# Hybrid decoder block on one core: order of the recurrence, the key products and the output weights, and level-5 products on all 128 rows

### What does this kernel compute?

```python
xn = rms_norm(h, norm_mix_w[l])
z = xn @ w_in[l]
rg_x, rg_y, q_raw, k_raw, v_raw, z_gate, b_raw, a_raw, gate_a, gate_b = split_cols(z, IN_SIZES)
xa = causal_depthwise_conv(rg_x, rg_conv_w[l]) + rg_conv_b[l]
ha = rg_lru(xa, ...)            # a, b from gates of xa; h_t = a_t h_(t-1) + mult * (i * x)
ya = (ha * jax.nn.gelu(rg_y)) @ w_branch_rg[l]
qkv = jax.nn.silu(causal_depthwise_conv(jnp.concatenate([q_raw, k_raw, v_raw], axis=-1), gdn_conv_w[l]))
# gated delta rule: for every head and chunk
t_mat = lax.linalg.triangular_solve(eye + a_mat, eye, left_side=True, lower=True, unit_diagonal=True)
...
yb = o.reshape(b_sz, t_len, GDN_VAL_DIM) @ w_branch_gdn[l]
mix = jax.nn.sigmoid(gate_a) * ya + jax.nn.sigmoid(gate_b) * yb
h = h + mix @ w_out[l]
h = h + moe_ffn(rms_norm(h, norm_ffn_w[l]), ...)
return rms_norm(h, norm_final_w)
```

### What was edited?

Four edits. VectorE runs the recurrence right behind the solver, ahead of the first q convolution, and ScalarE takes its square root ahead of the turning of the solved blocks. TensorE puts the products of the last key pair inside the first y projection, after 6 of its 16 matmuls. SyncE loads the weights of the second merge pair before the output weights. The level-5 product that took the first 64 rows and columns of two tiles takes all 128 of both.

```diff
--- before.py
+++ after.py
@@ -498,14 +498,15 @@
             def fill_mix(jj, p):
                 j = 2 * jj + p
                 for i, (src, width) in enumerate(((w_gates, SLOT), (w_br, D), (w_bg, SLOT))):
-                    if isinstance(jj, int):
+                    if isinstance(jj, int) and jj == 0:
                         sp.wait_ge((v_projected, q_projected, z_projected)[i], QKH - 1 + p)
                     else:
                         sp.wait_ge(mix_used[p][i], jj)
                     sp.dma_start(ring[:, S_MIX[p][i], 0:width], one(src[bass.ds(j, 1)])).then_inc(mix_loaded[p][i], 16)
 
-            for p in range(2):
-                fill_mix(0, p)
+            for jj in range(2):
+                for p in range(2):
+                    fill_mix(jj, p)
 
             w_out_v = w_out.rearrange("(i k p) n -> i p k n", k=2, p=P)
             sp.wait_ge(*G_act.past("og", QKH - 1))
@@ -523,7 +524,7 @@
                     src = down_rows[bass.ds(e, 1), k - 4]
                 sp.dma_start(piece(s), one(src)).then_inc(piece_loaded[s], 16)
 
-            with sp.Fori(1, KT // 2) as jj:
+            with sp.Fori(2, KT // 2) as jj:
                 for p in range(2):
                     fill_mix(jj, p)
             for k in range(AHEAD):
@@ -624,11 +625,14 @@
                     pe.wait_ge(*K_act.past("raw", 1))
                 pair(X_BANK[i], S_RGX[i % 2]).then_inc(x_projected, 1)
 
-            def rg_y(i):
-                pe.wait_ge(rgy_loaded[i % 2], 16 * (i // 2 + 1))
-                if i == 0:
-                    pe.wait_ge(*K_act.past("raw", 3))
-                pair(Y_BANK[i], S_RGY[i % 2]).then_inc(y_projected, 1)
+            def rg_y(i, a=0, b=2 * KT):
+                if a == 0:
+                    pe.wait_ge(rgy_loaded[i % 2], 16 * (i // 2 + 1))
+                    if i == 0:
+                        pe.wait_ge(*K_act.past("raw", 3))
+                ins = pair(Y_BANK[i], S_RGY[i % 2], a, b)
+                if b == 2 * KT:
+                    ins.then_inc(y_projected, 1)
 
             def rg_gates(i):
                 pe.wait_ge(rgg_loaded[i % 2], 16 * (i // 2 + 1))
@@ -657,8 +661,9 @@
             keys(3, 0, 16)
             rg_x(0)
             key_products(2)
-            rg_y(0)
+            rg_y(0, 0, 6)
             key_products(3)
+            rg_y(0, 6, 16)
             rg_gates(0)
             for i in range(1, RGB):
                 rg_x(i)
@@ -775,8 +780,8 @@
                     for u in (2 * c, 2 * c + 1):
                         o = (u % 2) * T
                         if lv == 5:
-                            mm(PS[0:HALF, PXA + c, o + P:o + P + LB], XU[0:HALF, par, u, 1, 0:HALF],
-                               P1s[0:HALF, u, 0:LB], start=True, stop=True)
+                            mm(PS[:, PXA + c, o + P:o + P + LB], XU[:, par, u, 1, :], P1s[:, u, 0:LB],
+                               start=True, stop=True)
                             ins = mm(PS[:, PXA + c, o:o + P], P1s[:, u, :], XU[:, par, u, 1, :], start=True, stop=True)
                         else:
                             ins = mm(PS[0:HALF, PXA + c, o:o + HALF], P1h[HALF:P, u, :],
@@ -1143,13 +1148,13 @@
                     act.wait_ge(*G_dve.past("ogt3", r - 1))
                 A(zs.rearrange("p n j c -> p (n j c)"), bank(PJZ), ACT.Tanh, scale=0.5).then_inc(*N_act.ends("tanh_z", r))
 
+            act.wait_ge(*C_dve.past("guard", RGB - 1))
+            A(mrg, mrg, ACT.Sqrt).then_inc(*Ct_act.ends("sqrt"))
             act.wait_ge(*S_dve.past("row1"))
             A(UX[:, 0].rearrange("p x s -> p s x"), UX[:, 1], ACT.Copy).then_inc(*S_act.ends("turned"))
             q_raw(0)
             tanh_q(0)
             square_q(0)
-            act.wait_ge(*C_dve.past("guard", RGB - 1))
-            A(mrg, mrg, ACT.Sqrt).then_inc(*Ct_act.ends("sqrt"))
             v_raw(0)
             tanh_v(0)
 
@@ -1530,9 +1535,9 @@
                 v.scalar_tensor_tensor(cv[:, :, :], thv[:, :, :], 1.0, cv[:, :, :], ALU.add, ALU.mult)\
                     .then_inc(*N.ends("silu_v", r))
 
+            recurrence()
             q_conv(0)
             q_silu(0)
-            recurrence()
             v_conv(0)
             v_silu(0)
```

### What did one profiled run look like?

The page is one execution under the profiler, slowest core; times in us unless marked ns, Lnnn a source line. Parts: engine busy times, 40 slices in busy tenths (PEclk is TensorE's granted clock), DMA queues, the critical chain, the costliest instruction groups (busy, mean ns, idle before and its releaser), DMA issues.

```text
span 1504.7 us, 17388 instructions
## 1 busy us (share of the span) xinstructions
PE 1405.9 (93%) x6798; PEld 736.7 (49%) x6798; DVE 430.2 (29%) x1051; ACT 218.2 (15%) x477; POOL 34.1 (2%) x35
## 2 busy tenths in 40 slices
PE   7999799999799989999999999999999999999997
PEld 6888688888688642333333333333333233332332
DVE  4577544443000132131131131122113112211312
ACT  1443222221000000011011011011101101110111
POOL 0000001100000000000000000000000000000000
PEclk9999899999899979999999999999999999999999
DMA  7460422421645537999999999999999999999993
GB/s 268 148 224 33 178 98 77 145 74 71 253 167 232 230 133 300 425 429 428 429 427 430 427 430 427 430 427 429 428 429 427 429 428 429 428 428 429 428 429 135
DMA packets 58047, 474.63 MB, mean 315 GB/s; under 512 B 17968, under 2 KB 22464, under 8 KB 28192
## 3 DMA queue, kind: packets, MB, share of 16 engines
q1 hardware_dynamic: 57008, 472.37, 75.8%
q10 hardware_dynamic: 1008, 1.84, 0.4%
HBM read 471.55 MB, written 2.64 MB: 315 GB/s over the span
## 4 chain that ended last, share of the span: by engine, by line
PE 55%; DMA 38%; DVE 4%; ACT 1%; issue 1%; SPq 0%; POOLq 0%; POOL 0%; DVEq 0%; ACTq 0%
DMA ring<-moe_gu 37%; PE PS L974 16%; PE PS L587 12%; PE PS L996 5%; PE PS L728 3%; PE PS L693 3%; PE PS L683 2%; PE PS L880 2%; PE PS L911 1%; PE PS L706 1%; PE PS L948 1%; PE PS L780 1%; DMA ring<-w_gates 1%; PE PS L917 1%; PE PS L642 1%
## 5 line engine op out<-in xcount | busy, mean ns | idle before, releaser
L974 PE MATMUL PS<-ring,cqk 128*64 128x512 f32 x1536 | 346.0, 598 | 40.9 <-DMA ring<-moe_gu 25.3
L974 PEld LDWEIGHTS PS<-ring,cqk 128*64 128x64 f32 x1536 | 105.1, 137 | 278.2 <-issue 220.6
L996 PE MATMUL PS<-ring,cv 128*64 128x512 f32 x1024 | 226.8, 595 | 0.0
L1784 DVE TENSOR_SCALAR og<-PS 128x512 f32<-128x512 f32 x32 | 22.1, 691 | 699.3 <-PE PS L974 699.3
L587 PE MATMUL PS<-xnT,ring 128*128 128x256 f32 x896 | 211.7, 389 | 8.3 <-DMA ring<-w_gates 8.3
L587 PEld LDWEIGHTS PS<-xnT,ring 128*128 128x128 f32 x896 | 170.2, 195 | 31.7 <-DMA ring<-w_gates 8.7
L996 PEld LDWEIGHTS PS<-ring,cv 128*64 128x64 f32 x1024 | 70.7, 137 | 135.1 <-issue 127.9
L974 PE MATMUL PS<-heads,cqk 128*64 128x512 f32 x512 | 116.9, 598 | 11.1 <-ACT og L1241 11.1
L1231 ACT ACTIVATE thv<-og 128x512 f32<-128x512 f32 x32 | 20.2, 630 | 549.8 <-DVE og L1784 549.8
L1772 DVE TENSOR_TENSOR h<-h,PS 128x512 f32<-128x512 f32 x132 | 81.8, 682 | 8.1 <-PE PS L948 8.1
L974 PEld LDWEIGHTS PS<-heads,cqk 128*64 128x64 f32 x512 | 33.9, 136 | 93.1 <-issue 67.8
(11 more groups left out here) (245 smaller groups left out, 1104.3 us busy)
## 6 DMA issues: line engine op xcount, KB each, us to landing
ring<-moe_gu SPq DMA_DIRECT2D x96, 2048.0 KB, 23.9
ring<-moe_down SPq DMA_DIRECT2D x64, 2048.0 KB, 21.7
heads<-moe_gu SPq DMA_DIRECT2D x32, 2048.0 KB, 22.5
ring<-w_gdn SPq DMA_DIRECT2D x20, 1024.0 KB, 6.7
ring<-w_rg SPq DMA_DIRECT2D x8, 1024.0 KB, 10.2
ring<-w_gates SPq DMA_DIRECT2D x8, 1024.0 KB, 4.9
ring<-w_bg SPq DMA_DIRECT2D x8, 1024.0 KB, 5.2
ring<-w_gdn SPq DMA_DIRECT2D x8, 512.0 KB, 4.5
```

The source lines that it names most:

```text
L974: ins = mm(PS[half * CAP:(half + 1) * CAP, bank_, :], lhsT, rhs, start=(k == 0), stop=(k == KT - 1))
L996: ins = mm(PS[half * CAP:(half + 1) * CAP, DN, :], hidT[:, f % 4, f // 4, :], piece(s)[:, (f % 4) * D + half * 512:(f % 4) * D + (half + 1 ...
L1784: v.tensor_scalar(eg_, bank(0), LIMIT, None, ALU.min).then_inc(*S.ends("g", it))
```

### How long did it take before?

| | before |
|---|---|
| time, median of 3 | 1506.55 us (1506.14 to 1508.85) |
| profiled execution, its own time | 1506.57 us |
| its span | 1504.7 us |
| mean granted TensorE clock | 0.979 |
| PE busy | 1405.9 us (93%) |
| DVE busy | 430.2 us (29%) |
| ACT busy | 218.2 us (15%) |
| chain that ended last | PE 55%, DMA 38%, DVE 4%, ACT 1%, issue 1% |
| DMA, mean over the span | 315 GB/s |

### What did the forecast say?

TensorE was taken to set the pace up to the experts, whose weight stream starts earlier by what it gains. Terms of 10.9 + 4.0 + 3.8 + 6.7 = 25.4 us gave 1481.1 us, range 1474 to 1490.

### Did it help?

The kernel now needs 1.8% less time.

The changed kernel takes 1479.24 us (median of 4, 1478.63 to 1481.42) against 1507.57 us (median of 4): a ratio of 0.9815, 95% interval 0.9803 to 0.9827. Its profiled execution took 1478.63 us, with a span of 1476.8 us against 1504.7, 27.9 us less.

What follows compares the result with a forecast made beforehand.

Steps and rivals of the forecast that it cites:

- merge weights loaded ahead of the output weights: At the second merge pair: TensorE's 8.3 us wait and 2.6 us of slow matmuls behind it both go, 10.9 us.
- level-5 product on the full array: In the level-5 systems: two products take at most 0.44 us instead of 0.65, 6.7 us over 8 head pairs.
- key products inside the y projection: At the second gate block: the 2.5 us wait ends and 16 matmuls lose 1.5 us of slow start, 4.0 us.
- recurrence and its square root: Ahead of the first v: recurrence behind the solver uses 3.7 us of idle time, taking 3.8 off TensorE's 9.8 us wait.

### Why was the prediction right?

The prediction was 1481.1 us (1474 to 1490) for a measured 1479.24, down from 1507.57. It said that TensorE sets the pace up to the experts and that their weights' stream begins earlier by what TensorE gains. Both hold. It then summed four terms to 25.4 us, one of them credited to the wrong half of its edit. With each edit undone alone, the stretch that holds it grew by (level 5: 5.6 us over seven of the eight head pairs, put up to eight):

| term | predicted us | measured us |
|---|---|---|
| merge weights loaded ahead of the output weights | 10.9 | 11.1 |
| level-5 product on the full array | 6.7 | 6.4 |
| key products inside the y projection | 4.0 | 4.9 |
| recurrence and its square root | 3.8 | 3.5 |
| sum | 25.4 | 25.9 |

The spans of the two profiled executions differ by 27.9 us, so 2.0 us lie beyond the four terms. The largest part, 2.25 us between the output projection and the first expert, lies where no edit touches the code (the last paragraph of this section); the prediction had no term for it.

**Main cause: the load order.** In SyncE's order the second merge pair's gate weights stood behind 4 MB of output weights that are needed some 106 us later (508.77 against 402.59 us in the old timeline). These in turn waited for the last head pair's output, so SyncE stood 37.0 us at that wait with the gate weights' load behind it. From the old kernel's list of SyncE's waits, its chain that ended last, and its PE views by windows:

```profile
SPq L513 <- ACT og L1185: 37.0, 1, 37.0
```

```profile
390.20 12.35 DMA ring<-w_gates
```

```profile
402.00:412.00 10.00, 9.41 (x32) 7.91 (x33) 0.00 (x0) 0.00 (x0) 0.00 (x0) 0.72 0.87 359
```

The load was issued at 390.20 us and landed 12.35 us later, behind the 4 MB. In the changed kernel SyncE issued it at 347.24 us, 32 us before TensorE needed it. How much of the old wait was the late issue and how much the 4 MB in front, no run separates. TensorE waited 8.32 us, and came back at a lower clock: the next 32 matmuls took 9.65 us against 7.07, at a granted clock of 0.72 over those 10 us (1.0 is 2.4 GHz; it changes between that and 1.2 GHz) against 1.00 later. In the changed kernel both are gone. With that one edit undone, a wait of 8.21 us and 9.82 us for the 32 matmuls came back, and the stretch took 11.1 us longer. The later place of the output weights costs nothing: TensorE does not wait for them.

**The gain passes through the experts undiminished.** From the first expert product to the end the kernel took 937.67 us before and 937.55 after, and 937.3 to 937.8 in five of six variants, though the start moved by up to 28 us. The sixth, with 940.35 us, had a slightly lower clock there (0.99). SyncE's waits in the changed kernel show what releases the first slots of the stream, TensorE's products of the merge (L698) and of the output projection (L885):

```profile
SPq L536 <- PE PS L698: 32.0, 2, 16.9
SPq L536 <- PE PS L885: 26.1, 2, 19.7
```

So the stream moves with these stages. In the changed kernel's chain that ended last, TensorE leads through the first experts, to 780 us, and the weight loads do from there on. The part that is bound by DMA took none of the gain, because its start was TensorE's to set.

**Level 5.** The prediction priced the new pair of products at no more than 0.44 us from a product of 256 columns, against 0.65 us; measured is 0.45. It named a change of tile shape as the cost. A variant with all 128 rows but only 64 columns kept the full 0.65 us, so it is the change in columns that costs here. The Trainium skill, TensorEngine Tiling (Array Packing), section Key Properties, has it that changing the tiling mode, not just the tile, drains the engine. The traces agree that such a change costs, 0.20 us for each of 32 systems (8 head pairs with 4 each), with more work in the faster form; the drain itself they do not show.

**Key products.** VectorE's systems began at 65.11 instead of 69.70 us, 4.6 us earlier, and TensorE's wait of 2.46 us at the second gate block ended. With the key products put back alone, the stretch to the end of that block took 4.9 us more. The term was 0.9 us too small: the prediction took 1.5 us for the slow block, by the ratio of other matmuls (which gives 1.4), where the trace shows 5.38 against 3.62 us, 1.8, and it left out 0.7 us from the first gate block on. That block started 0.45 us earlier, and from its start to the second block another 0.24 us went. Ahead of it TensorE had stood 0.40 us; by the code it waited there for VectorE's work on the key products' sums, while the profile names no releaser.

**Recurrence: right sum, wrong credit.** The prediction had the recurrence "started behind the solver" win the 3.8 us. With the recurrence put back behind q and only the square root left early, TensorE reached the first v products 62.66 us after the second gate block; with both moved it was 62.92, and before 66.42. So the whole 3.5 us, and 0.26 more, is the square root's, as one execution shows it in a stretch that repeats within 0.12 us: it used to stand on ScalarE between q and the recurrence with a table load, 3.74 us of idle VectorE. Its new place hides it behind the solver's last rows. The recurrence's own move trades one wait of TensorE (6.03 us) for two (2.15 and 3.35) and runs its scans into GpSimd's work. That the term came out at nearly its size is luck in this: the idle 3.74 us could be had without moving the recurrence.

**What the sum did not hold: the granted clock.** The stretch from the output projection to the first expert fell from 58.26 to 56.01 us, though no edit touches its code. Views of that stretch by windows, before and then after (window; length; busy us and instructions of PE, PEld, DVE, ACT, POOL; granted clock; DMA share; GB/s):

```profile
508.80:567.00 58.20, 48.01 (x145) 25.00 (x143) 18.41 (x58) 4.40 (x9) 1.11 (x2) 0.80 0.45 169
```

```profile
483.20:539.20 56.00, 45.79 (x145) 24.12 (x144) 18.34 (x57) 4.40 (x9) 1.11 (x2) 0.86 0.48 176
```

The kernel with the key products put back had in it:

```profile
487.90:549.10 61.20, 50.94 (x147) 25.86 (x146) 18.49 (x58) 4.40 (x9) 1.12 (x2) 0.77 0.43 161
```

The work is the same and the clock is 0.80, 0.86 and 0.77. The length took one of three values, near 56.0, 58.3 and 61.1 us, and did not go with any one edit: with the new load order kept, all three occurred. Whether the edits together make the short value likelier is open. None of the twelve executions of the old kernel was shorter than 1505.99 us, where 56.0 us in this stretch would have given some 1504.3 (an estimate, its profiled execution less 2.25 us), while three of the four of the changed kernel, the profiled one with 56.01 us among them, lie within 0.7 us. Why one execution gets one value and not another was not isolated. The Trainium skill, TensorE: Matmul & The Clock Gate, Part 1: The HAM clock gate, says that the number of slow matmuls varies from run to run of one kernel. The times here fit that, with four executions of one kernel from 1485.05 to 1492.99 us, but only one of them was traced, so the number itself is not shown.

### What carries over to other kernels?

In a queue that issues loads in one order, sort by when the consumer needs the data, and put no wait for a late event ahead of a load whose slot is free: 4 MB and their wait of 37 us ahead of 1 MB cost 8.3 us of TensorE's waiting and 2.6 us of slow matmuls behind it. Price a wait of TensorE with the slow stretch after it, from rows at either clock. When an edit moves two things, undo each: here the one that gives it its name was worth -0.3 us, and the square root beside it 3.8.

### What was not expected of the hardware?

- A 64-column product between 128-column ones costs 0.20 us more a pair than the same product with all 128 columns, whether it has 64 or 128 rows. In the narrow form its weight load is shorter, 0.13 for 0.19 us, and still the pair is slower.
- VectorE and GpSimd slowed each other when both combined two SBUF tensors: GpSimd's product of masks took 3.40 us beside the recurrence and 1.28 us alone, the longest scan 1.65 us for 0.69. VectorE's first product of the recurrence, which began 0.02 us before GpSimd's, kept its 2.29 us; the scan behind it is what lost time. The Trainium skill, SBUF — State Buffer, section Who interferes with whom, states that a VectorE instruction with two SBUF inputs contends with a GpSimd instruction that reads SBUF; these rows agree.
- Stretches of 63 to 220 us with the same code repeated within 0.12 us from kernel to kernel, while the 56 us ahead of the experts scattered by 5.1 us with the granted clock, and the 26 us at the start by 2.6 us with a granted clock of 1.00 in the longest. So an edit worth 3.5 us could be read to a tenth from one trace, where medians of four executions scattered by more than that.
